# A two-layer streaming encoder: its set-up, the hand-over between layers, and a loop written out

## Chip, cores and metric

One core of a Trainium2 chip. The metric is the device time of one execution in microseconds (us), the median of three runs. Engines by their names in the profile: PE is TensorE (PEld its weight load), DVE VectorE, ACT ScalarE, POOL GpSimd, SP SyncE, which here only issues transfers (SPq; a q marks an engine's queue of instructions).

## What is computed

1024 prompt tokens and 8 x 16 sample tokens, 1152 in all, with 1024 features, pass two layers in f32:

```
h = rmsnorm(x, norm1_g);  z = h @ w_in               # columns split among four groups
x = x + [mla(z) | diff(z) | sgu(z) | gdn(z)] @ w_out
x = x + convffn(rmsnorm(x, norm2_g))                  # 1024 -> 2 x 2816 -> 1024, causal depthwise conv of width 3
...
y = rmsnorm(x, final_g)                               # after both layers
# rmsnorm(x, g) = x * rsqrt(mean(x*x) + eps) * g ;  diff adds a bias from a 32 x 4 table by distance to its scores
```

The caches and states that the layers hand back are outputs too.

## The kernel before

**Layout.** x lies in SBUF as `x[128, KD, TOK]`: KD = 8 tiles k of 128 features, TOK = 1152 tokens in NB = 3 blocks b of BLK = 384. Each f32 product is made as a split product of three fast matmuls: every factor is cut into a high part (rounded to fp32r) and a low part (the rest), and high x high, high x low and low x high are added in PSUM (L264 to L268). So a row tile of h needs a *row* (x times gain times inverse root, VectorE), a *high* (a copy on ScalarE, L677) and a *low* (a subtraction on VectorE for even k, on GpSimd for odd k, L607); they go to `h2[:, 0]` and `h2[:, 1]`. Weights come in tiles of 512 KB into two slots `wf` (L244), get their high on ScalarE (L253) and their low on GpSimd (L261) in three slots `ws`. Semaphores order all this by counts written out by hand; each engine has its own queue in program order.

**Norms.** The squares of a block's 8 tiles are added up to `ss[:, b, :]`; a matmul with a matrix of ones sums them over the partitions into PSUM, `invert_sums` (L582: scale and add, L584; reciprocal, L585) works in place on VectorE, and ScalarE's root (sqrt) puts the inverse root back into `ss[:, b, :]`.

**Stages.** The program is a row of stages. A stage ends when all its engines have come to the end of their part: `clear` has GpSimd clear the stage's semaphores and puts a barrier (L195 to L209). The order is: `start_stage`; then in a hardware loop over the layers (`nc.Fori(0, DEPTH)`, L2767) `diff_stage` (the first product stage), eleven more, the last of them `ffn_stages`, and `clear(lsem)`, a second clear and barrier for the semaphores that live through a layer; then `y_stage`, the output stage.

- `start_stage` (set-up, L2657). SP's queue: the t5 table and its one-hot matrix, x in three transfers of 1536 KB with the constants (695 KB) between the first and the second, gains, the store of the distance table `t5_far` (L2684), two weight tiles, then, when that store has landed, 20 reads of it in shifted form into `fl` (L2690 to L2697), and the copies of layer 1's first two weight tiles and of the next gains into a DRAM buffer `w_next` and `gains`, for each pass of the loop (L2700 to L2704), and, when the bias is there, its two stores (L2706, L2707) and a wait for all of them. TensorE: the table product (L2715), the sums of blocks 0 and 1 (L2718), the flips, f32 matmuls that turn `fl` around (L2722 with 512 columns, two; L2723 with 272). ScalarE squares a whole block at a time (L2731) and takes the roots of blocks 0 and 1 (L2734). VectorE makes the distance table, adds squares over the tiles (L2742), inverts blocks 0 and 1 and copies the bias from PSUM (L2759 to L2763). Block 2's sum is left to the next stage.
- `diff_stage` (L587). `rows(b)` on VectorE makes the 8 rows of a block (L710) and, between them, the even lows; block 0 also holds VectorE's half of the first weight tile's low (L715), GpSimd has the other half (L662). Between block 0 and block 1 stands block 2's inversion. `full` is a ring of 16 row tiles. TensorE takes the units (column tile n, block b) in the order (0,0), (1,0), (0,1), (1,1), (0,2), (1,2), then n = 2 and 3; each is 24 matmuls. The keys, queries and values that come out are stored and stacked later.
- `ffn_stages` (L2063). Up tiles and down tiles are interleaved. A down step adds two down tiles to x in 24 units of 6 matmuls each (`down_unit`), in four PSUM banks; VectorE adds each unit to x (L2325). In the last down step the units go block by block, and while they do ScalarE squares the finished tiles (L2228, L2233), GpSimd adds the squares (L2188), TensorE sums blocks 0 and 1 (L2162), VectorE inverts them behind unit m = 5 of the next block (L2348), and ScalarE takes their roots (L2237). SP loads the next layer's first weights (L2101).
- `y_stage` (L2620). Block 2's sum, inversion and root, 24 rows `yT` (L2651) and six stores (L2631).

## Time and profile before

| what | us |
|---|---|
| median of three runs (lowest, highest) | 3473.15 (3465.68, 3477.53) |
| the profiled execution, its time | 3469.05 |
| its span, first to last instruction | 3467.3 |
| PE busy | 3233.4 |
| DVE busy | 2013.4 |
| ACT busy | 902.0 |
| POOL busy | 895.5 |

The granted TensorE clock is 0.962 of full speed in the mean. A timeline row gives start and duration, the engine with its line, operation and tiles, the count of merged instructions, and in brackets the idle time of the engine before it and what ended that. Most of the span is the two layers, whose stages between the first and the last are not touched by the change.

### The profile page before, as it was taken

To read this page: it belongs to the slowest core of one execution; us is meant where nothing else is said; L and a number is where in the kernel's file an instruction comes from. 1 tells how busy PE (TensorE), PEld (TensorE's weight loads), DVE (VectorE), ACT (ScalarE), POOL (GpSimd) and SP (SyncE) were. 2 spreads that over 40 slices of the span, in tenths; PEclk is the share of its full clock that TensorE was granted. 3 is DMA by queue.
4 is the path that set the end of the run, shared out by engine and by line. 5 is a ranking of instruction groups with operands and counts; after the bars stand their busy time and mean duration, and the time that the engine had idled before them with its cause. 6 is when DMAs were issued, how large, how long until landed. Compare 5 with 4: busy or idle time off the path is not lost. (4 is left out here: it accounts for less than half of the span.)

```text
span 3467.3 us, 57285 instructions
## 1 busy us (share of the span) xinstructions
PE 3233.4 (93%) x23900; PEld 3038.1 (88%) x23900; DVE 2013.4 (58%) x3542; ACT 902.0 (26%) x1650; POOL 895.5 (26%) x786
## 2 busy tenths in 40 slices
PE   5999997889999999999989999879899999999996
PEld 4988975779999999999978898658799999999996
DVE  7396564562656655565566855546437555555556
ACT  3244244233211111111233432532422111111112
POOL 3231110223322222222342312011243222222223
PEclk8999998799999999999999999979899999999998
DMA  6633231101111111111155322320011111111112
GB/s 211 193 96 109 84 111 65 60 18 43 41 43 37 49 37 37 49 37 43 36 176 151 102 77 88 119 93 9 29 41 49 37 37 49 37 43 43 43 43 72
DMA packets 124019, 237.40 MB, mean 68 GB/s; under 512 B 34276, under 2 KB 84708, under 8 KB 120360
## 3 DMA queue, kind: packets, MB, share of 16 engines
q1 hardware_dynamic: 123752, 233.65, 20.8%
q8 instruction: 191, 3.13, 0.4%
q14 instruction: 76, 0.62, 0.1%
HBM read 176.70 MB, written 56.54 MB: 67 GB/s over the span
## 5 line engine op out<-in xcount | busy, mean ns | idle before, releaser
L266 PE MATMUL PS<-h_split,w_split 128*128 128x384 f32 x3072 | 1063.6, 346 | 23.7 <-PEq L203 10.5
L268 PE MATMUL PS<-h_split,w_split 128*128 128x384 f32 x3072 | 1041.2, 339 | 0.0
L267 PE MATMUL PS<-h_split,w_split 128*128 128x384 f32 x3072 | 1036.4, 337 | 0.0
L261 POOL TENSOR_TENSOR w_split<-w_full,w_split 128x1024 fp32r<-128x1024 f32 (+1 forms) x194 | 471.8, 2432 | 962.7 <-ACT w_split L253 962.7
L266 PEld LDWEIGHTS PS<-h_split,w_split 128*128 128x128 f32 x3072 | 581.7, 189 | 41.3 <-issue 25.8
L267 PEld LDWEIGHTS PS<-h_split,w_split 128*128 128x128 f32 x3072 | 581.1, 189 | 2.5
L268 PEld LDWEIGHTS PS<-h_split,w_split 128*128 128x128 f32 x3072 | 580.8, 189 | 0.0
L253 ACT CAST w_split<-w_full 128x1024 fp32r<-128x1024 f32 (+1 forms) x194 | 202.0, 1052 | 1310.5 <-PE PS L268 1168.6
L2325 DVE TENSOR_TENSOR x<-x,PS 128x384 f32<-128x384 f32 x528 | 285.7, 553 | 179.4 <-PE PS L268 177.8
L266 PE MATMUL PS<-ffn_act,w_split 128*128 128x384 f32 x1056 | 368.6, 349 | 8.3 <-POOL w_split L261 7.1
L267 PE MATMUL PS<-ffn_act,w_split 128*128 128x384 f32 x1056 | 357.4, 338 | 0.0
L268 PE MATMUL PS<-ffn_act,w_split 128*128 128x384 f32 x1056 | 356.8, 338 | 0.0
L266 PEld LDWEIGHTS PS<-ffn_act,w_split 128*128 128x128 f32 x1056 | 199.2, 189 | 29.0 <-DVE x L2325 20.6
L2275 DVE TENSOR_TENSOR ffn_row<-PS,square_sums 128x384 f32<-128x384 f32 x176 | 93.4, 551 | 207.9 <-PE PS L268 205.6
L267 PEld LDWEIGHTS PS<-ffn_act,w_split 128*128 128x128 f32 x1056 | 199.4, 189 | 0.5
L268 PEld LDWEIGHTS PS<-ffn_act,w_split 128*128 128x128 f32 x1056 | 199.5, 189 | 0.0
L2296 DVE SCALAR_TENSOR_TENSOR ffn_gate<-ffn_row,par,ffn_gate 128x584 f32<-128x584 f32 x176 | 175.2, 1020 | 1.8
L2279 DVE TENSOR_TENSOR ffn_row<-PS,square_sums 128x256 f32<-128x256 f32 x88 | 37.4, 425 | 235.2 <-PE PS L268 235.2
L2296 DVE SCALAR_TENSOR_TENSOR ffn_up<-ffn_row,par,ffn_up 128x584 f32<-128x584 f32 x176 | 141.5, 844 | 3.0
L2181 POOL COPY ffn_new<-ffn_row 128x2 f32<-128x2 f32 x88 | 17.3, 197 | 477.8 <-DVE ffn_row L2280 477.7
L266 PE MATMUL PS<-o_hi,w_split 128*128 128x384 f32 x384 | 131.2, 342 | 4.3 <-PEq L203 4.3
L1470 ACT ACTIVATE diff_P<-PS,diff_stat 128x128 f32<-128x128 f32 (+7 forms) x128 | 95.8, 748 | 139.6 <-DVE diff_stat L1394 139.4
(388 smaller groups left out, 4903.2 us busy)
## 6 DMA issues: line engine op xcount, KB each, us to landing
w_full<-in_w_up SPq DMA_DIRECT2D x88, 512.0 KB, 3.3
w_full<-in_w_down SPq DMA_DIRECT2D x44, 512.0 KB, 3.3
w_full<-in_w_in SPq DMA_DIRECT2D x38, 512.0 KB, 3.4
kq_keep<-split_rows SPq DMA_DIRECT2D x128, 128.0 KB, 2.4
kq_row<-kq_keep SPq DMA_DIRECT2D x32, 512.0 KB, 4.4
x<-x_keep SPq DMA_DIRECT2D x2, 4608.0 KB, 17.0
w_full<-in_w_out SPq DMA_DIRECT2D x16, 512.0 KB, 3.3
gdn_y<-y_keep SPq DMA_DIRECT2D x2, 3456.0 KB, 11.6
```

The source lines that it names most:

```text
L253: act.copy(ws[:, n % SSLOTS, 0, 0:w], wf[:, n % WSLOTS, 0:w]).then_inc(w_hid, 1)
L261: pool.tensor_tensor(ws[:, n % SSLOTS, 1, 0:w], wf[:, n % WSLOTS, 0:w], ws[:, n % SSLOTS, 0, 0:w].bitcast(F32), ALU.subtract).then_inc(w_l ...
L266: pe.matmul(out, w_hi, a_hi, start=first, stop=False)
L267: pe.matmul(out, w_hi, a_lo, start=False, stop=False)
L268: return pe.matmul(out, w_lo, a_hi, start=False, stop=last)
L1470: act.activation(Pb[:, v % 2, c, 0:n], S(c)[:, 0:n], ACT.Exp, bias=stat[:, 0, v, c:c + 1], accum_out=stat[:, 1, v, c:c + 1]).then_inc(p_do ...
L2181: pool.tensor_copy(new[:, t, 0:pad], row[:, SEQ:SEQ + pad])
L2275: dve.tensor_tensor(row[:, pad + b * BLK:pad + (b + 1) * BLK], src, ss[:, b, :], ALU.mult).then_inc(upf, 1)
L2279: dve.tensor_tensor(row[:, pad + 2 * BLK:pad + SEQ], src[:, 0:rest], ss[:, b, 0:rest], ALU.mult)
L2296: ins = dve.scalar_tensor_tensor(out=acc[:, a:b], in0=row[:, tap + a:tap + b], scalar=w(tap), in1=acc[:, a:b], op0=ALU.mult, op1=ALU.add)
L2325: dve.tensor_tensor(xs, xs, PS[:, 4 + u % 4, 0:BLK], ALU.add).then_inc(added, 1)
```

## The change

The hardware loop becomes a Python loop, so each layer's code stands in the program by itself and can differ; `clear(lsem)` goes into the last stage's clear. In the set-up, x comes as two halves of block 0 on SP's queue and blocks 1 and 2 on ScalarE's; the constants are loaded after the table's store; TensorE sums the squares itself (8 f32 matmuls with ones per block, blocks 1 and 2 behind the flips); only block 0 is inverted, and its 8 rows and highs are made there; the four weight copies and two gain copies inside DRAM go; the two bias copies of the samples move to ScalarE; the bias stores are awaited in the next stage, before its bias load, by a semaphore that lives through the layer. `diff_stage` makes blocks 1 and 2 alone, each behind its own inversion and root, and what is missing of block 0's lows: all 8 in layer 0, four in layer 1. In the last down step of `ffn_stages`, VectorE makes the low of the last weight tile, TensorE begins four units with the tile that is there already, and block 0's rows of the next layer (highs and four lows with them) or of the output are made between block 2's units; in layer 0 block 1's inversion and root are left to `diff_stage`, in layer 1 they come after the units. `y_stage` makes 16 rows instead of 24. The scratch tiles of the set-up lie elsewhere, since h2 is now written there. The diff, cut to its core, with 8 blanks of indentation taken off:

```diff
+next_rows = (at("next_rows_even", [P, KD, BLK], R(24, 32544)), at("next_rows_odd", [P, KD, BLK], R(28)))
+yT = at("yT", [P, KD, TOK], R(8))
+EARLY_LOWS = 4
...
-def stage(*names):
+def stage(*names, also=()):
...
             yield block, sems
-        clear(sems)
+        clear([*sems, *also])
...
+    begun, early = 1, (EARLY_LOWS if l > 0 else 0)
...
+            if b >= begun:
+                eng.wait_ge(hh, nth(b, k))
+            return eng.tensor_tensor(h2[:, 1, k, cols], full(b, k), h2[:, 0, k, cols].bitcast(F32), ALU.subtract)
...
+            sp.wait_ge(hf, KD * len(blocks))
+            if l == 0:
+                sp.wait_ge(bias_kept, 32)
...
+            if l > 0:
+                pe.matmul(PS[:, 7, 0:BLK], ones[:, :], ss[:, NB - 1, :], start=True, stop=True).then_inc(smr, 1)
...
@@ -672,17 +690,19 @@
...
-            highs(0)
+            def root(b, bank):
+                act.wait_ge(rcd, b)
+                act.sqrt(ss[:, b, :], PS[:, bank, 0:BLK]).then_inc(rtd, 1)
...
+            root(1, 3)
             highs(1)
+            root(2, 7)
             highs(2)
             w_high(act, DQK_W + 2)
             act.wait_ge(xa, 16)
...
+            def weight_low():
+                dve.wait_ge(fhi, 1)
+                dve.tensor_tensor(ws[:, 0, 1, 0:HALF_W], wf[:, 0, 0:HALF_W],
+                                  ws[:, 0, 0, 0:HALF_W].bitcast(F32), ALU.subtract).then_inc(flo, 1)
...
-            rows(0)
-            dve.wait_ge(smr, 1)
+            weight_low()
+            for k in range(early, KD, 2):
+                low(dve, 0, k).then_inc(hld, 1)
+            invert_sums(dve, link, PS[:, 3, 0:BLK]).then_inc(rcd, 1)
+            dve.wait_ge(rtd, 1)
+            rows(1)
+            if l > 0:
+                dve.wait_ge(smr, 1)
             invert_sums(dve, link, PS[:, 7, 0:BLK]).then_inc(rcd, 1)
-            rows(1)
-            dve.wait_ge(rtd, 1)
+            dve.wait_ge(rtd, 2)
             rows(2)
             dve.wait_ge(cin, 32)
             for e, (a, c) in enumerate((("lam_q1", "lam_k1"), ("lam_q2", "lam_k2"))):
...
+            sp.dma_start(gnext[:, :], d["final_g"] if final else d["par"][l + 1][:, g_lo:g_hi]).then_inc(gin, 16)
...
+            for i in range(0 if final else WSLOTS):
...
+                sp.dma_start(wf[:, i, 0:KD * P], w_source(l + 1, DQK_W + i)[0]).then_inc(nwi, 16)
...
+            for half in range(2 if final else 0):
+                ks = slice(KD // 2 * half, KD // 2 * (half + 1))
+                sp.wait_ge(nfull, KD // 2 * (half + 1))
+                sp.dma_start(d["o_y"][:, ks, 0:BLK], yT[:, ks, 0:BLK]).then_inc(y_out, 16)
...
+            if n < len(tiles) - 1:
+                w_low(pool, FFN_W + n)
...
+                    first = c * KD * NB
+                    ahead = 4 if c == LAST else 0
+                    pe.wait_ge(w_lod, FFN_W + n + (0 if ahead else 1))
                     pe.wait_ge(alo, 2 * (c + 1))
-                    for u in range(c * KD * NB, (c + 1) * KD * NB):
+                    for u in range(first, first + ahead):
+                        pe.wait_ge(added, u - 3)
+                        half_unit(u, 0)
+                    if ahead:
+                        pe.wait_ge(w_lod, FFN_W + n + 1)
+                    for u in range(first, first + KD * NB):
                         m, b = down_unit(u)
...
+                        if u >= first + ahead:
+                            if u >= 4:
+                                pe.wait_ge(added, u - 3)
+                            half_unit(u, 0)
+                        half_unit(u, 1).then_inc(dnr, 1)
...
+            def next_high(m):
+                act.wait_ge(nfull, m + 1)
+                act.copy(h2[:, 0, m, 0:BLK], next_rows[0][:, m, :]).then_inc(nhigh, 1)
...
-            next_squares(2)
-            next_root(1)
+            for m in next_squares(2):
+                if not final:
+                    next_high(m)
+            if final:
+                next_root(1)
...
+            def last_low():
+                n = W_TILES - 1
+                w = KD * P
+                dve.wait_ge(w_lod, n)
+                dve.wait_ge(w_hid, n + 1)
+                dve.tensor_tensor(ws[:, n % SSLOTS, 1, 0:w], wf[:, n % WSLOTS, 0:w],
+                                  ws[:, n % SSLOTS, 0, 0:w].bitcast(F32), ALU.subtract).then_inc(w_lod, 1)
...
+            def next_row(k):
+                if k == 0:
+                    dve.wait_ge(gin, 16)
+                    dve.wait_ge(nrt, 1)
+                dst = yT[:, k, 0:BLK] if final else next_rows[0][:, k, :]
+                dve.scalar_tensor_tensor(out=dst, in0=x[:, k, 0:BLK], scalar=gnext[:, k:k + 1], in1=ss[:, 0, :],
+                                         op0=ALU.mult, op1=ALU.mult).then_inc(nfull, 1)
...
                     for u in range(c * KD * NB, (c + 1) * KD * NB):
+                        if u == LAST * KD * NB:
+                            last_low()
                         next(conv, None)
                         add(u)
                         m, b = down_unit(u)
-                        if c == LAST and b >= 1 and m == 5:
-                            dve.wait_ge(nrd, b)
-                            invert_sums(dve, link, PS[:, b - 1, 0:BLK]).then_inc(nrc, 1)
+                        if c == LAST and b == 1 and m == 5:
+                            invert_next(0)
+                        if c == LAST and b == 2:
+                            next_row(m)
                     assert next(conv, None) is None
+            if final:
+                invert_next(1)
+            else:
+                for k in range(EARLY_LOWS):
+                    dve.wait_ge(nhigh, k + 1)
+                    dve.tensor_tensor(h2[:, 1, k, 0:BLK], next_rows[0][:, k, :],
+                                      h2[:, 0, k, 0:BLK].bitcast(F32), ALU.subtract)
...
-            for b in range(NB):
...
                 if b == NB - 1:
                     dve.wait_ge(rtd, 1)
                 for k in range(KD):
                     dve.scalar_tensor_tensor(out=yT[:, k, cols], in0=x[:, k, cols], scalar=gnext[:, k:k + 1],
                                              in1=ss[:, b, :], op0=ALU.mult, op1=ALU.mult).then_inc(rows, 1)
-                if b == 0:
-                    dve.wait_ge(smr, 1)
-                    invert_sums(dve, link, PS[:, 7, 0:BLK]).then_inc(rcd, 1)
+                    if b == 1 and k == 3:
+                        dve.wait_ge(smr, 1)
+                        invert_sums(dve, link, PS[:, 7, 0:BLK]).then_inc(rcd, 1)
...
-            for b in range(NB):
-                cols = slice(b * BLK, (b + 1) * BLK)
-                sp.dma_start(x[:, :, cols], d["xT"][:, :, cols]).then_inc(x_in[b], 16)
-                if b == 0:
-                    sp.dma_start(cst[:, :], d["consts"]).then_inc(const_in, 16)
+            for h in range(2):
+                sp.dma_start(x[:, halves_of(h), 0:BLK], d["xT"][:, halves_of(h), 0:BLK]).then_inc(x_in[0][h], 16)
...
             sp.wait_ge(t5_out, 2)
             sp.dma_start(d["t5_far"], t5v[0:HEADS, :]).then_inc(t5_stored, 16)
+            sp.dma_start(cst[:, :], d["consts"]).then_inc(const_in, 16)
             for i in range(WSLOTS):
                 sp.dma_start(wf[:, i, 0:KD * P], w_source(0, DQK_W + i)[0]).then_inc(w_in, 16)
             sp.wait_ge(t5_stored, 16)
...
-            sp.dma_start(d["bias_p"], bias_p[:, :, :]).then_inc(t5_stored, 16)
-            sp.dma_start(d["bias_s"], bias_s[:, :]).then_inc(t5_stored, 16)
-            sp.wait_ge(t5_stored, 48)
+            sp.dma_start(d["bias_p"], bias_p[:, :, :]).then_inc(bias_kept, 16)
+            sp.wait_ge(bias_s_ready, 1)
+            sp.dma_start(d["bias_s"], bias_s[:, :]).then_inc(bias_kept, 16)
...
+                for k in range(KD):
+                    pe.wait_ge(sqr, 2 * b + k // HALF + 1)
+                    mm = pe.matmul(PS[:, SUM_BANK[b], 0:BLK], ones[:, :], sq[:, b % 2, k, :],
+                                   start=(k == 0), stop=(k == KD - 1))
+                mm.then_inc(smr, 1)
...
+            pe.wait_ge(ones_ready, 1)
+            sums(0)
             pe.wait_ge(const_in, 16)
             pe.wait_ge(t5_read, 16 * 20)
             for c in range(2):
                 pe.matmul(PS[:, 1 + c, :], C("flip"), fl[:, 512 * c:512 * c + 512], start=True, stop=True)
-            pe.matmul(PS[:, 3, 0:272], C("flip16"), fl[:, 1024:1296], start=True, stop=True).then_inc(flip_ready, 1)
+            pe.matmul(PS[:, 5, 0:272], C("flip16"), fl[:, 1024:1296], start=True, stop=True).then_inc(flip_ready, 1)
+            sums(1)
+            sums(2)
...
+            def squares(b):
+                cols = slice(b * BLK, (b + 1) * BLK)
+                if b == 2:
+                    act.wait_ge(smr, 1)
+                for h in range(2):
+                    act.wait_ge(x_in[b][h], 16)
+                    act.activation(sq[:, b % 2, halves_of(h), :], x[:, halves_of(h), cols],
+                                   ACT.Square).then_inc(sqr, 1)
+
+            for b in range(1, NB):
+                cols = slice(b * BLK, (b + 1) * BLK)
+                act.dma_start(x[:, :, cols], d["xT"][:, :, cols]).then_inc(x_in[b][0], 16)
+            squares(0)
+            squares(1)
+            act.wait_ge(rcd, 1)
+            act.sqrt(ss[:, 0, :], PS[:, SUM_BANK[0], 0:BLK]).then_inc(rtd, 1)
+            squares(2)
+            for k in range(KD):
+                act.wait_ge(nfull, k + 1)
+                act.copy(h2[:, 0, k, 0:BLK], next_rows[0][:, k, :])
+            act.wait_ge(flip_ready, 1)
+            act.copy(bias_s[:, 0:256], PS[:, 5, 0:256])
+            act.copy(bias_s[:, 256:384].rearrange("p (b i) -> p b i", i=16),
+                     PS[:, 5:6, 256:272].to_broadcast([P, DEC_BATCH, 16])).then_inc(bias_s_ready, 1)
...
+            dve.wait_ge(smr, 1)
+            invert_sums(dve, link, PS[:, SUM_BANK[0], 0:BLK]).then_inc(rcd, 1)
+            dve.wait_ge(w_in, 16 * (WSLOTS + 1))
+            dve.wait_ge(rtd, 1)
+            for k in range(KD):
+                dve.scalar_tensor_tensor(out=next_rows[0][:, k, :], in0=x[:, k, 0:BLK], scalar=gnext[:, k:k + 1],
+                                         in1=ss[:, 0, :], op0=ALU.mult, op1=ALU.mult).then_inc(nfull, 1)
             dve.wait_ge(flip_ready, 1)
             link(dve.tensor_copy(bias_p[:, :, :], PS[:, 1:3, :].rearrange("p a (h c) -> p (a h) c", c=256)))
-            dve.tensor_copy(bias_s[:, 0:256], PS[:, 3, 0:256])
-            dve.tensor_copy(bias_s[:, 256:384].rearrange("p (b i) -> p b i", i=16),
-                            PS[:, 3:4, 256:272].to_broadcast([P, DEC_BATCH, 16])).then_inc(bias_ready, 1)
+            dve.sem_inc(bias_ready, 1)
             dve.tensor_scalar(bias_p[0:64, :, 192:256], bias_p[0:64, :, 192:256], NEG, None,
...
-with nc.Fori(0, DEPTH) as l:
+for l in range(DEPTH):
...
-    clear(lsem)
```

## Rows read from the trace of the kernel before

**Rows 1.** The page: busy time by engine; a group by line with its mean in ns.

```profile
PE 3233.4 (93%) x23900; PEld 3038.1 (88%) x23900; DVE 2013.4 (58%) x3542; ACT 902.0 (26%) x1650; POOL 895.5 (26%) x786
...
L2325 DVE TENSOR_TENSOR x<-x,PS 128x384 f32<-128x384 f32 x528 | 285.7, 553 | 179.4 <-PE PS L268 177.8
```

**Rows 2.** Timeline of the set-up: start, duration (us), engine, line, operation, idle before.

```profile
8.91 2.76 ACT L2731 ACTIVATE sq<-x 128x3072 f32<-128x3072 f32 x1 [6.89 <-DMA x<-in_xT]
11.28 0.50 SPq L2684 DMA_DIRECT2D t_by_distance<-t5v  x1
...
19.07 2.76 ACT L2731 ACTIVATE sq<-x 128x3072 f32<-128x3072 f32 x1 [1.42 <-DMA x<-in_xT]
19.45 1.75 SPq L2690 DMA_DIRECT2D fl<-t_by_distance  x4
...
29.90 3.67 PE L2722 MATMUL PS<-fl,cst 128*128 128x512 f32 x4 [0.97 <-DMA fl<-t_by_distance]
...
33.41 0.62 PE L2723 MATMUL PS<-fl,cst 128*128 128x272 f32 x2
...
39.92 0.43 SPq L2707 DMA_DIRECT2D bias_samples<-bias_s  x1
43.55 0.62 ACT L679 CAST w_split<-w_full 128x512 fp32r<-128x512 f32 x1 [10.88 <-PEq L203]
```

**Rows 3.** Timeline of the first product stage, layer 0, VectorE and GpSimd.

```profile
46.42 1.31 POOL L607 TENSOR_TENSOR h_split<-h_rows,h_split 128x384 fp32r<-128x384 f32 x1
...
46.80 1.34 DVE L607 TENSOR_TENSOR h_split<-h_rows,h_split 128x384 fp32r<-128x384 f32 x1
...
56.69 1.96 DVE L710 SCALAR_TENSOR_TENSOR h_rows<-x,next_gain,square_sums 128x384 f32<-128x384 f32 x3
...
74.04 0.55 DVE L607 TENSOR_TENSOR h_split<-h_rows,h_split 128x384 fp32r<-128x384 f32 x1
```

**Rows 4.** The loop's turn: its timeline, then queue instructions (count, ns min/median/max).

```profile
1739.97 0.99 POOL L2188 TENSOR_TENSOR square_sums<-square_sums,ffn_sq_odd 128x384 f32<-128x384 f32 x1 [1.26 <-ACT ffn_sq_odd L2233]
1741.11 0.99 POOL L2188 TENSOR_TENSOR square_sums<-square_sums,ffn_sq_even 128x384 f32<-128x384 f32 x1
...
1747.18 1.65 PE L636 MATMUL PS<-square_sums,ones 128*128 128x384 f32 x2 [9.87 <-issue]
...
L2767 PEldq COMPARE_BRANCH  x2: 79/1866/3652, 1743.5 to 3446.8; - x2
...
L209 PEldq DRAIN  x26: 672/1678/4143, 29.9 to 3446.9; - x26
```

**Rows 5.** Timeline of the first product stage, layer 1, VectorE's last low.

```profile
1778.18 0.55 DVE L607 TENSOR_TENSOR h_split<-h_rows,h_split 128x384 fp32r<-128x384 f32 x1
```

**Rows 6.** Timeline of the last down step, layer 0, by engine.

```profile
1689.26 1.23 DVE L2315 TENSOR_TENSOR ffn_act<-ffn_up,ffn_act 128x1024 fp32r<-128x1024 f32 x1
...
1705.68 2.34 POOL L261 TENSOR_TENSOR w_split<-w_full,w_split 128x1024 fp32r<-128x1024 f32 x1 [23.84 <-ACT w_split L253]
...
1708.07 0.44 PE L266 MATMUL PS<-ffn_act,w_split 128*128 128x384 f32 x1 [3.55 <-POOL w_split L261]
...
1709.79 0.52 PE L268 MATMUL PS<-ffn_act,w_split 128*128 128x384 f32 x1
...
1722.35 0.81 PE L2162 MATMUL PS<-square_sums,ones 128*128 128x384 f32 x2
...
1731.70 0.49 ACT L2237 ACTIVATE square_sums<-PS 128x384 f32<-128x384 f32 x1
```

**Rows 7.** Timeline of layer 1's end and output stage; then chain that ended last.

```profile
3444.43 0.99 POOL L2188 TENSOR_TENSOR square_sums<-square_sums,ffn_sq_even 128x384 f32<-128x384 f32 x1
3446.82 4.32 DVE L2651 SCALAR_TENSOR_TENSOR yT<-x,next_gain,square_sums 128x384 f32<-128x384 f32 x8 [3.71 <-PEq L203]
...
3451.14 0.49 DVE PS L584
...
3451.65 2.57 DVE PS L585
```

## Prediction before the change was run

> **What bounds the kernel now.** I read the page first: TensorE is busy for 93% of the span [rows 1]. A change elsewhere can only win where TensorE stands still, so I went to the timeline at the places that the diff touches: the set-up (0 to 43.5 us), the first product stage of each layer, the last down step of each layer, the turn of the loop, and the output stage. In the set-up TensorE runs a dozen short matmuls; the stage ends when the last bias store, issued at 39.92, has landed, and the next stage opens at 43.55 [rows 2]. In the first product stage VectorE makes the normalised rows and TensorE waits for them [rows 3, 5]. At the loop's turn no engine works from 1742.1 to 1747.2 [rows 4]. In the last down step TensorE stops for 3.55 us before 1708.07, for a weight half that GpSimd subtracts (2.34) [rows 6].
>
> **Set-up.** Before: add-reduces and two inversions on VectorE, then the bias copies, the stores and the wait for them. After, nothing waits for the stores, so the stage ends with TensorE's queue: table product, eight matmuls of block 0's squares, the three flip matmuls, sixteen matmuls for blocks 1 and 2. Its start is set by the distance table. Before, the table store is issued at 11.28 behind all three x blocks, and SP goes on at 19.45, just after the third block has landed (ScalarE takes it at 19.07) [rows 2]. After, blocks 1 and 2 come from ScalarE's queue and the store stands behind block 0 alone. No row shows two queues at work. The bounds are the landing of the first block as it is now, 8.9, and of all three, 19.0. Between these two 10.2 us went to two blocks of 1536 KB and the constants' 695 KB, so a block needs 4.2, and the first started at 4.7. If the two queues share evenly, block 0 is whole after two blocks' worth: 4.7 + 2 x 4.2 = 13.1. I take that, between the ends. The store lands at 13.5, the twenty reads need the 10.45 us that lie between 19.45 and TensorE's start at 29.90, so the flips start at 23.9, and take 4.1 (29.90 to 34.03) [rows 2]: 28.0. Block 0's eight matmuls lie before that: first half from about 10, second from 14.5. At the low clock two flips of 512 columns take 3.67, so 384 columns take 1.3 to 1.4 each, and all eight are done by 20. Then sixteen: at the high clock half of that, 0.65 each (a single one with its filling takes 0.81 [rows 6]), 10.4; at the low clock 21. The flips raise the clock: after 3.5 us of them, the last, of 272 columns, runs in 0.62 for both records [rows 2]. So 28.0 + 10.4 = 38.4, and with the barrier the next stage opens at 39.3: **-4.2**. Bounds: -8 with the table store at 9, +6 with all sixteen at the low clock. The Trainium skill (DMA: Bandwidth & Descriptors, Issuing engines are not separate DMA queues) speaks against the second queue: transfers of several queues share the same DMA engines and only issue time is saved. By it block 0 lands near the even share and the sum stands; with a path of its own for each queue it would land at 8.9 and the set-up gain 8.
>
> VectorE's new work in this stage (inversion 3.1, eight rows at 0.54 [rows 7]) and ScalarE's eight copies lie under this: sums at 20, root at 24, rows to 28.5, copies to 31, bias copies behind the flips to 31. Their cover is the sixteen matmuls; without it the stage would end near 33. The four weight copies inside DRAM and two gain copies that go had been issued behind the reads and delayed nothing: 0.
>
> **First product stage, layer 0.** Gone: eight rows of block 0 and eight copies. New in front of block 1's rows: its inversion and root; new in front of block 2's: the same. Now VectorE comes to block 1's rows at 56.69, 13.1 after opening, and ends block 2's at 74.6, +31.0 [rows 3]. After: weight half to +1.3, while GpSimd does its own to +2.4; then four lows, each in turn with one of GpSimd's. A low that starts while GpSimd is in one takes 1.34 instead of 0.55 [rows 3], and GpSimd's takes 1.31 [rows 3], so a pair costs 1.3; the fourth low ends at +6.8. Inversion (scaling 0.5 and reciprocal 2.57 [rows 7], 3.1 with the hand-over) +9.9, root and hand-over 0.6: +10.5, which is 2.6 earlier. The rows of both blocks need 17.9 (56.69 to 74.6), and between them now stands a second inversion with its root, 3.7: +32.1. **+1.0** (0 to +2): the second inversion had no place here before. TensorE's next two units end with the last low, so it is on the path.
>
> **Last down step, layer 0.** The last weight half goes to VectorE: 1.23 for 1024 columns, against 2.34 on GpSimd [rows 6]. With the cast's end at 1705.6 it is ready at 1706.9, not 1708.0, and by then four half units of 0.53 are done: 3.2 us ahead. The stop shrinks to 0.5 us, so the low clock that followed (0.52 a matmul at 1709.79) does not come; if it lasts the 3.5 us of the flips, at half the rate, it costs 1.7. But the end isn't TensorE's. Block 0's sum waits for seven GpSimd adds of 1.14 from start to start [rows 4] and is there at 1718.3; its place in TensorE's queue is after twelve units, about the same time; VectorE comes to the inversion two units later and ends it at 1724, ScalarE loads its table and has the root at 1727.4 instead of 1732.2 [rows 6]. From there each unit of block 2 has an add (0.55, [rows 1]), a row (0.54, [rows 7]) and on GpSimd a square add (0.99, [rows 4]); the row and the square add read two SBUF tiles and take turns, 1.5 us a unit against 1.14 to 1.16 now. Eight units: square adds end at 1739.2, then four lows at 0.47 to 0.55: 1741.1, where the stage ends at 1742.1 now. **-1.0**. Bounds -4 (no turns) and +3 (GpSimd twice per row).
>
> **The turn of the loop.** Now: the last add ends at 1742.1, TensorE starts at 1747.2; its branch takes 3.65 of that against 0.08 at the exit [rows 4], where the step from 3445.4 to 3446.8 is 1.4 with two clears [rows 7]. After: no branch, one clear. Taken: 0.9. **-4.2** (-3.5 to -4.5).
>
> **First product stage, layer 1.** Here four of block 0's lows are made and block 2's sum is a matmul at the opening, as now. Weight half, two lows in turn: +4.2; inversion +7.3; rows from +7.9, with the same 17.9 and 3.7 to +29.5. Now they end at 1778.7 [rows 5], +31.4 from 1747.3, and TensorE's fifth unit waits for the low behind them: **-1.9** (-1 to -2.5).
>
> **Last down step, layer 1.** As above without copies and lows, but the second inversion now follows the last row: 1738.2 + 3.1 + 0.6 = 1741.9 on layer 0's scale. **-0.2** (-3 to +3). One clear less: **-0.5**.
>
> **Output stage.** Block 0's eight rows (4.32) [rows 7] are made already and stored before; the inversion stays, sixteen rows stay, the last store stays. **-4.2**.
>
> **Sum.** -4.2 + 1.0 - 1.0 - 4.2 - 1.9 - 0.2 - 0.5 - 4.2 = -15.2. The profiled execution took 3469.05 (span 3467.3): 3453.9. It lies 4.1 below the median of the three runs (3473.15), and these spread over 12; their median less 15.2 is 3458.0. I say 3457.0, between these, nearer the median.
>
> **Rivals.** (a) *The set-up gives nothing*: the sixteen matmuls run at the low clock, or block 0 waits for all of x (store at 19.5, then flips, sums: end 45). For: in the set-up TensorE stands idle before the flips. Against: the last flip matmul is at the high clock. Set-up +2 to +6, total -9 to -5: 3464 to 3468. 0.15. (b) *The rows in the down step cost what they save*: VectorE and GpSimd block each other beyond turns, TensorE stops on its four banks and loses its clock: +3 in each layer, total -8: 3465. For: the 1.34 low. Against: the adds read PSUM and are at 0.55 beside GpSimd throughout. 0.10. (c) *More than forecast*: early table store, TensorE's head start kept to the end: 3447 to 3450. 0.07. (d) *Slower*: the second copy of the code is fetched with a stall at each stage boundary, as at the loop's turn. There are 26 boundaries [rows 4]; it decides from (15.2 + 10.4) / 26 = 1.0 us each, and at 1.5 each gives +39 - 15 = 3497. Against: the first pass is straight code too, and its set-up's end, with the same clear and barrier, goes over into the next stage in the 3.6 us that hold two stores as well [rows 2]. 0.04. The Trainium skill (Runtime: NRT & Kernel Launch, Instruction fetch mechanics) has straight code prefetched and only a taken branch to a page outside the window stalled: by it (d) adds nothing and the turn's gap goes wholly; the branch of 3.65 us agrees. (e) *It does not do what it says*: the loop is unrolled but the gap stays for another reason (5.1 us, all engines): total -11, 3462, at the edge. 0.06, half of it under no change. The forecast: 0.58.
>
> A measurement of this kernel tells 0.3% (10.4 us) from no change. The forecast's own range is 3450 to 3463; with (a), (b) and (c) 3446 to 3468.5. Faster: the forecast, (c), half of (e), and parts of (a) = 0.70; within 0.3%: 0.25; slower: (d) and a down step that loses far more = 0.05.
>
> **What would show it.** Flips starting near 24 and the second stage opening near 39; block 1's rows at +10.5 and +7.9; a TensorE stop of about 0.5 before the last down step and no low clock behind it; the first layer's end to the second's start under 1 us; rows of block 2's units spaced 1.5; first output row of block 1 at the opening of the output stage. The set-up ending behind 43, or units spaced over 2, would make the prediction wrong.

## The result and the profile after

The changed kernel took 3452.88 us (median of 6 runs, 3449.07 to 3458.85) against 3473.36 (6 runs, 3465.68 to 3477.53): ratio 0.9944, 95% interval 0.9933 to 0.9954. Two later sets of runs gave 0.9947 (0.9934 to 0.996) and 0.9961 (0.9948 to 0.9974). By the three ratios the change is worth 13 to 20 us, and the first set lay on the good side. The forecast was 3457.0 with 3446 to 3468.5. The profiled execution took 3453.28, its span is 3451.5.

The page of the changed kernel, first the busy times, then the queues that fetch code (before: 191 packets with 3.13 MB, and 76 with 0.62):

```profile
PE 3243.1 (94%) x23942; PEld 3039.6 (88%) x23942; DVE 2001.9 (58%) x3541; ACT 902.0 (26%) x1655; POOL 887.2 (26%) x782
...
q8 instruction: 190, 3.11, 0.4%
...
q14 instruction: 64, 0.52, 0.1%
```

TensorE is busy for 10 us more than before [rows 1] in a span 16 us shorter (the sums of squares are its work now): what went is idle time. Where, is told by cutting the span at instructions that all kernels share: ScalarE's first cast of a stage, and its last cast of a weight tile in each layer (1704.56 before, 1702.22 after). "Rest" is all that lies between these stretches, code that the diff doesn't touch. A span is given to 0.1 us only, and the output stage, which ends with it, is no finer. All in us; the second and third profile are those of the first experiment, "unrolled" is the kernel before without its loop, told below.

| stretch | before | after | again | third | unrolled | forecast | measured |
|---|---|---|---|---|---|---|---|
| set-up, to the next stage's first cast | 43.55 | 42.48 | 42.49 | 41.55 | 43.22 | -4.2 | -1.4 |
| first product stage, layer 0 | 90.45 | 89.84 | 89.76 | 89.93 | 89.86 | +1.0 | -0.6 |
| last cast of layer 0 to layer 1's first | 42.75 | 36.55 | 36.57 | 36.56 | 38.75 | -1.0 - 4.2 | -6.2 |
| first product stage, layer 1 | 89.96 | 86.87 | 87.63 | 86.90 | 90.96 | -1.9 | -2.8 |
| last cast of layer 1 to the first output row | 38.86 | 37.29 | 37.29 | 37.30 | 38.91 | -0.2 - 0.5 | -1.6 |
| output stage | 20.48 | 15.96 | 15.91 | 15.98 | 20.54 | -4.2 | -4.5 |
| sum | 326.05 | 308.99 | 309.65 | 308.22 | 322.24 | -15.2 | -17.1 |
| rest | 3141.25 | 3142.51 | 3145.65 | 3145.08 | 3144.96 | 0 | |

"Measured" is the mean of the three profiles less before. It agrees with the three ratios, whose mean of 0.9951 is -17.1 us of 3473.

The timeline of the set-up after, which answers to [rows 2] (start, duration, engine, line, operation, idle before), and one line of the DMA view, ScalarE's first transfer (KB, us from issue to landing):

```profile
7.67 0.32 SPq L2769 DMA_DIRECT2D t_by_distance<-t5v  x1
...
11.24 1.48 ACT L2819 ACTIVATE sq<-x 128x1536 f32<-128x1536 f32 x1 [7.83 <-DMA x<-in_xT]
12.86 7.91 PE L2795 MATMUL PS<-sq,ones 128*128 128x384 f32 x16 [6.45 <-ACT sq L2819]
15.53 4.23 ACT L2819 ACTIVATE sq<-x 128x1536 f32<-128x1536 f32 x3 [2.81 <-DMA x<-in_xT]
...
26.62 3.75 PE L2806 MATMUL PS<-fl,cst 128*128 128x512 f32 x4 [5.85 <-DMA fl<-t_by_distance]
...
31.07 10.74 PE L2795 MATMUL PS<-sq,ones 128*128 128x384 f32 x32
...
42.48 0.62 ACT L696 CAST w_split<-w_full 128x512 fp32r<-128x512 f32 x1 [10.63 <-PEq L205]
```

```profile
x<-in_xT ACTq DMA_DIRECT2D x1, 1536.0 KB, 8.5
```

Block 1's transfer, issued at 0.74 on ScalarE's queue, had landed at 9.2. Block 0, on SP's queue, came later: ScalarE could take its halves at 11.24 and 15.53. The table store, issued at 7.67 behind them, let SP go on at 16.24. The flips start 10.4 behind that, as forecast, but at 26.62 and not at 23.9; sixteen sums of 10.74 end at 41.8. TensorE stands idle for 5.85 before the flips, and behind that its granted clock is at the lower level (0.50, 1.2 GHz, in the windows from 26 to 31), so the flips run at half speed. In the third profile the clock is back sooner (0.82 from 29 to 31), which makes that set-up's 0.9 less.

The last down step and the turn after, which answer to [rows 4, 6]:

```profile
1702.22 1.05 ACT L255 CAST w_split<-w_full 128x1024 fp32r<-128x1024 f32 x1 [15.17 <-PE PS L270]
1703.72 1.23 DVE L2387 TENSOR_TENSOR w_split<-w_full,w_split 128x1024 fp32r<-128x1024 f32 x1 [0.95 <-ACT w_split L255]
1705.00 0.44 PE L268 MATMUL PS<-ffn_act,w_split 128*128 128x384 f32 x1 [0.74 <-DVE w_split L2387]
...
1725.04 0.49 ACT L2283 ACTIVATE square_sums<-PS 128x384 f32<-128x384 f32 x1
...
1729.17 0.90 DVE L2399 SCALAR_TENSOR_TENSOR next_rows_even<-x,next_gain,square_sums 128x384 f32<-128x384 f32 x1
...
1735.10 2.75 DVE L2433 TENSOR_TENSOR h_split<-next_rows_even,h_split 128x384 fp32r<-128x384 f32 x4
...
1738.77 0.62 ACT L696 CAST w_split<-w_full 128x512 fp32r<-128x512 f32 x1 [3.04 <-PEq L205]
```

TensorE waits 0.74 for the weight half where it waited 3.55. Block 0's root comes 22.8 after the cast (27.1 before). A row takes 0.90 and the rows follow each other at 1.28. The lows end at 1737.85; 0.92 later the next layer opens, where 5.2 lay between. So of the -6.2 of this stretch the turn is -4.3 and the step itself -1.9.

The output stage after (its first rows, then the rest), which answers to [rows 7]:

```profile
3433.98 0.49 ACT L2283 ACTIVATE square_sums<-PS 128x384 f32<-128x384 f32 x1 [3.36 <-DVE PS L587]
3435.54 2.21 DVE L2734 SCALAR_TENSOR_TENSOR yT<-x,next_gain,square_sums 128x384 f32<-128x384 f32 x4 [1.60 <-PEq L205]
...
3440.73 6.35 DVE L2734 SCALAR_TENSOR_TENSOR yT<-x,next_gain,square_sums 128x384 f32<-128x384 f32 x12
```

Sixteen rows instead of 24; but ahead of the stage ScalarE stands 3.36 waiting for the second inversion, which now follows the last row.

### The profile page after: what moved, and what is told of

Its sections match the earlier page's. It is cut to its first block and busy times, and to the rows that moved or that the text cites. A ratio compares the mean times of both kernels' runs of the same rounds, so it can differ in the third digit from the quotient of the medians.

```text
span 3451.5 us, 56818 instructions
## 1 busy us (share of the span) xinstructions
PE 3243.1 (94%) x23942; PEld 3039.6 (88%) x23942; DVE 2001.9 (58%) x3541; ACT 902.0 (26%) x1655; POOL 887.2 (26%) x782
## 3 DMA queue, kind: packets, MB, share of 16 engines
q1 hardware_dynamic: 121096, 227.35, 20.3%
## 5 line engine op out<-in xcount | busy, mean ns | idle before, releaser
L2334 DVE TENSOR_TENSOR ffn_row<-PS,square_sums 128x256 f32<-128x256 f32 x88 | 37.3, 424 | 235.4 <-PE PS L270 235.4
```

What stands on the lines that cost most here:

```text
L2334: dve.tensor_tensor(row[:, pad + 2 * BLK:pad + SEQ], src[:, 0:rest], ss[:, b, 0:rest], ALU.mult)
```

## The experiments

**The same kernel again, twice.** In the first profile the second layer's attention-and-delta stage, which the diff doesn't touch, was 3.2 us longer than before. Is that the change?

> The changed kernel, unaltered, profiled a second time. In its first profile the second layer's attention-and-delta stage gave back 3.2 us of what had been won before it: 205.4 us between the stages' first casts against 202.2 in the kernel before, most of it in one wait of TensorE for GpSimd's q_stack copy, whose transfer took 5.5 us from issue to use against 4.1. Theory A: chance of one execution, a transfer that came late once; then this profile has that stage at 202 to 203 us, and its span is 3 us shorter, near 3448.5. Theory B: the change causes it (another code path or another phase of the loads in the second pass), then it is at 205 again with the same wait. Time 3450 to 3456 by both.

> The changed kernel once more, beside the three that follow. All theories: 3450 to 3459. It gives the middle of the kernel a third profile: if the second layer's attention-and-delta stage is at 203.8 to 205.4 us again, as in the five unrolled profiles so far, while the first layer's has been between 199.8 and 205.2, the give-back is no chance of one execution; at 200 to 203 it is.

Measured: 3457.24 us (3450.49 to 3461.03, 6 runs) and 3458.12 (3455.07 to 3461.5, 5 runs). That stage took 202.15 before and 205.37, 204.80, 202.31 after; over all fourteen profiles it took 201.2 to 205.5, and its copy in layer 0, which is the same code in every one of them, 199.8 to 205.2. The whole rest took 3141.3 to 3150.9. So the give-back is put down to chance (theory A). The profile of before has the shortest rest of all, and the median of its runs is 4.3 above that profile; with only one profile of that kernel it can't be excluded that the change has a small part in it. A difference of two spans is good to some 5 us only. The cut stretches repeat far better: in these three profiles within 0.02 us the two last steps, 0.1 the output stage, 0.2 and 0.8 the product stages, 1.0 the set-up. Over all the runs below that leave a stretch's code as it is, the product stages spread more, 89.02 to 90.39 in layer 0 and 86.87 to 88.00 in layer 1, and the set-up takes 41.41 to 42.49. What moves the rest was not found. Short stretches of a lower granted clock stand at other places in each profile, but their number doesn't follow the length (the stage took 199.8 with one such stretch and 202.5 with one too). This stays open.

**The loop alone.** The kernel before, with one line changed:

```diff
-        with nc.Fori(0, DEPTH) as l:
+        for l in range(DEPTH):
```

> The kernel before with one edit: the loop over the layers is a plain loop of the building program, so the second layer's code follows the first's without a branch; the clearing of the long-lived semaphores stays. Theory A (the forecast): the 5.1 us at the turn are the branch and what it fetches; the gap from the last add to the next stage's first instruction falls to 0.9 plus a second clear of about 0.5, so 1.4; -3.7 us, near 3469.5 against the median of 3473.2, and no other gap between stages grows. Rival (the loop gap stays): the gap is the barrier of all engines and stays at 5, time unchanged. Rival (code fetch): each of the second layer's 13 or so boundaries is longer by 1 us or more, 3480 or over.

Measured: 3470.4 us (3459.83 to 3477.05, 11 runs) against 3474.51, ratio 0.9988 (0.9977 to 0.9998). The stretch with the turn fell from 42.75 to 38.75: -4.0, a little more than the 3.7 expected. Between the last work of layer 0 and the opening of layer 1 lie 1.19 instead of 5.2. Of the other stretches only the second product stage is longer by more than 0.1, by 1.0, and after the change this stage varies by as much between profiles. The spans are equal (3467.2, 3467.3) only since this profile's rest is 3.7 longer; the medians say -4.1. The gap was the jump: the rival that it stays is out, and so is the slower rival of a stall of 1 us or more at every boundary, which would have made the kernel longer. The code queues bear it out: this kernel's fetch 189 packets with 3.10 MB and 65 with 0.53, no more than the loop's. The Trainium skill (Runtime: NRT & Kernel Launch, Instruction fetch mechanics) had the stall on the taken jump alone; the runs agree.

**The set-up: later transfers.** ScalarE issues blocks 1 and 2 of x when half of block 0 is there.

```diff
+                    act.wait_ge(x_in[0][0], 16)
                     for b in range(1, NB):
```

> The changed kernel, but ScalarE issues the two transfers of blocks 1 and 2 of x only when the first half of block 0 has landed. Theory A (the transfers of both queues share the same bandwidth, so block 0 was late by the bytes of the others, and the table store behind it): block 0's second half lands near 9 instead of 15.5, the table store near 9.7 instead of 16.2, the twenty reads and the flips follow 10.4 later, at 20 instead of 26.6, and the next stage opens at 36 instead of 42.5: -6.5 us. Theory B (the store or its reads wait for something else, or the later transfers hold up the reads instead): the flips stay at 24 to 27 and the stage opens at 40 to 43.

Measured: 3457.72 us (5 runs), 0.9954 (0.9941 to 0.9967). The store has landed at 8.76 instead of 16.24 and ScalarE squares both halves of block 0 from 9.39 without a wait, as theory A has it. But the twenty reads, issued from 8.76 to 18.6, now take 5.3 to 8.8 us to land (1.5 to 4.8 before), and the flips start at 24.21: theory B for the end. The stage opens at 40.23, 1.2 to 2.3 earlier than in the nine profiles with the changed kernel's own set-up. The timeline of SP, then of TensorE:

```profile
6.19 0.32 SPq L2769 DMA_DIRECT2D t_by_distance<-t5v  x1
...
8.76 2.67 SPq L2776 DMA_DIRECT2D fl<-t_by_distance  x4
...
24.21 3.75 PE L2806 MATMUL PS<-fl,cst 128*128 128x512 f32 x4 [5.40 <-DMA fl<-t_by_distance]
```

Block 0 was late by the bytes of the others; taken out there, these bytes delay the reads.

**The set-up: block 1's sums before the flips.**

```diff
                     sums(0)
+                    sums(1)
                     pe.wait_ge(const_in, 16)
...
-                    sums(1)
                     sums(2)
```

> The changed kernel, but TensorE sums block 1's squares before the flip matmuls instead of behind them, in the 5.9 us that it stood idle waiting for the table's reads. Theory A (the sixteen matmuls of blocks 1 and 2 are on the path that ends the set-up, the cover before the flips is free): eight of them leave the tail, 5.4 us, and they run from 20.8 to 26.1 at the high clock, so the flips start at 26.6 as now and take 3.7 or less; the next stage opens at 37 instead of 42.5: -5.4 us. Rival (the eight run at the low clock, 1.0 us each, to 28.9): the flips start 2.3 later; -3 us. If something else ends the stage (the bias stores' issue, the casts of block 0) it opens at 40 or later.

Measured: 3452.04 us (3445.49 to 3454.09, 5 runs), 0.9929 (0.9917 to 0.9942). The stage opens at 34.77, 7.7 earlier than in the first profile, more than expected. TensorE's timeline:

```profile
12.82 12.28 PE L2795 MATMUL PS<-sq,ones 128*128 128x384 f32 x32 [6.24 <-ACT sq L2819]
26.53 1.96 PE L2807 MATMUL PS<-fl,cst 128*128 128x512 f32 x4 [1.43 <-DMA fl<-t_by_distance]
28.32 0.62 PE L2808 MATMUL PS<-fl,cst 128*128 128x272 f32 x2
28.78 5.32 PE L2795 MATMUL PS<-sq,ones 128*128 128x384 f32 x16
```

The flips start where they did, yet need 2.25 to the next operation instead of 4.45: TensorE had stood for 1.43 and not for 5.85, and the clock stayed at its upper level (1.00 in the windows from 20 to 34). So the idle time before the flips cost twice, 5.4 for the sums behind them and 2.2 by the clock (1.5 in the third profile, where the clock rose sooner).

**The set-up: all of x on one queue, in order**, together with the early sums.

```diff
-                    for h in range(2):
-                        sp.dma_start(x[:, halves_of(h), 0:BLK], ...)
...
+                    for h in range(2):
+                        act.dma_start(x[:, halves_of(h), 0:BLK], ...)
                     for b in range(1, NB):
```

> The kernel with block 1's sums before the flips, and all of x on ScalarE's queue in order (block 0's halves, then blocks 1 and 2), while SP's queue holds only the table, its store, the reads, the gain, the constants and the weights. Theory A (each queue works in order; block 0 and the table store were late because ScalarE's queue got about twice the bandwidth of SP's, with block 1 landing at 9.2 before block 0): block 0's halves land near 6 and 8.5, the store near 9.7 instead of 16.2, the last read is issued at 19 and the flips start at 21 to 22, with sixteen matmuls of squares before them; they take 2.6 and the last eight 5.4; the next stage opens at 30 to 32 instead of 34.8 (with the early sums alone) and 42.5. Theory B (the reads wait for all the bytes in flight, whichever queue they are on, as with the later start, where they took 8.6 us to landing): flips not before 23.5, the stage opens at 32.5 to 34. If the store is late again (16), it opens at 34.8. Time: 3445 to 3452.

Measured: 3450.07 us (3447.07 to 3452.79, 5 runs), 0.993 (0.9917 to 0.9944). Block 0's halves came at 5.75 and 7.95, and sixteen sums were done at 20.5. But the store, issued at 9.12, held SP until 13.56, and the reads behind it took 4.6 to 7.4 to land (the medians of their three groups); the flips start at 25.37 behind 4.86 of idling and need 3.94 to the next operation, and the stage opens at 35.31: no gain over the early sums alone. Theory A fell on the store, theory B is near. In none of the three orders do the flips, which wait for the last read, start before 24.2. The two versions beat the kernel before and, by the medians, the changed one by 1 to 8 us; by the stretches they take 6 to 8 us less in the set-up.

**The weight half back on GpSimd, no head start**, in both layers, run twice.

```diff
-                    if n < len(tiles) - 1:
-                        w_low(pool, FFN_W + n)
+                    w_low(pool, FFN_W + n)
...
-                            ahead = 4 if c == LAST else 0
+                            ahead = 0
...
-                                if u == LAST * KD * NB:
-                                    last_low()
```

> The changed kernel, but the last weight half is subtracted by GpSimd again and TensorE starts no half units ahead of it, in both layers. Theory A (the forecast): the half is ready 1.1 us later, the 3.2 us of the head start are lost and a low clock follows (1.7); but the step's end hangs on block 0's sum and then on the row and square-add pairs of 1.28 a unit, so of these 6 us at most 1 to 2 us per layer reach the end: +2 to +4 in all. Rival B (TensorE is what the adds wait for all along): +5 to +6 per layer, 3463 or more. Rival C (nothing of it reaches the end): both last down steps end within 0.5 us of now, time unchanged.

> The last weight half back on GpSimd and no head start, a second time. The first profile had 3.1 us more in the first layer and 4.2 more in the second, 7.3 in all, while the medians differed by 11. Theory A (7.3 is the price and the rest is what executions differ by): the median is 6 to 9 us above the unaltered kernel's run on the same chip, and the profile again shows 3.1 and 4.2. Theory B (the later phase costs more elsewhere): 10 or more again, with a stage outside the down steps longer in the profile.

Measured: 3466.75 us (11 runs), 0.9984 (0.9975 to 0.9993), then 3464.65 (9 runs), 0.998 (0.997 to 0.9989), 6.5 above the unaltered kernel on the same chip. The last step of layer 0 takes 39.35 both times instead of 36.56, that of layer 1 41.59 and 40.40 instead of 37.29: 5.9 to 7.1. My expectation of 2 to 4 was too low. The second run's theory A holds for the time; its steps are 2.8 and 3.1 longer, not 3.1 and 4.2 again.

**The half on VectorE, but no head start.** Only `ahead = 0` of the edit above.

> The changed kernel with VectorE subtracting the last weight half, but without TensorE's four half units ahead of it. Theory A (each of the two edits gives about its share of the earlier start): the first add comes 2 us later than now and block 0's root too, so about +2 in the first layer and +2 to +3 in the second, +4 to +5 in all, the rest of the 7.3 us being the 1.1 us by which GpSimd is slower. Rival B (only the low matters: 1.1 us earlier and no low clock behind it): within 1 us of now. Rival C (the head start is everything): +7.

Measured: 3463.27 us (8 runs), 0.9971 (0.9959 to 0.9983), against 0.9961 for the unaltered kernel beside it. The steps take 40.01 and 40.58: +3.5 and +3.3, close to rival C's sum (the head start is everything). In layer 0 this is even worse by 0.7 than with GpSimd's slower half, and the reason is in the clock. The first matmul behind the stop in layer 0 and the windows around it (length, PE busy, then the other engines; the granted clock is the third column from the end), first for VectorE's half without a head start, then for GpSimd's in the second of its two runs:

```profile
1706.12 0.69 PE L268 MATMUL PS<-ffn_act,w_split 128*128 128x384 f32 x1 [2.81 <-DVE w_split L2387]
```

```profile
1705.34:1707.34 2.00, 1.22 (x4) 1.22 (x5) 0.72 (x1) 0.00 (x0) 0.00 (x0) 0.69 0.22 47
1707.34:1709.34 2.00, 2.00 (x8) 2.00 (x7) 0.56 (x1) 0.30 (x1) 0.00 (x0) 0.50 0.81 223
```

```profile
1712.41 0.45 PE L268 MATMUL PS<-ffn_act,w_split 128*128 128x384 f32 x1 [3.55 <-POOL w_split L263]
```

```profile
1710.90:1712.90 2.00, 0.49 (x3) 0.49 (x4) 0.00 (x0) 0.00 (x0) 1.46 (x1) 1.00 0.00 0
1712.90:1714.90 2.00, 2.00 (x13) 2.00 (x12) 0.63 (x2) 0.52 (x1) 0.00 (x0) 1.00 0.80 158
```

Behind the stop of 2.81 the clock fell to its lower level (0.50: 1.2 GHz), behind this one of 3.55 it did not, and before the change, behind one of 3.55, it did [rows 6]. Layer 1 shows the same: low behind 2.46 here, low in one of GpSimd's two runs and not in the other, which is the 1.2 us between their 41.59 and 40.40. So rival C's cause is not shown. With these 1.2 taken as the clock's price in each layer, the head start is worth 2.3 and 2.1, theory A's sizes. VectorE's half is worth 1.0 in layer 1, where a run of either kind fell to the low clock (41.59 and 40.58), and some 0.5 in layer 0 with the same 1.2 taken off. Theory A had left the clock out.

With the head start, stops of 0.71 to 0.74 in layer 0 and 0.36 to 0.39 in layer 1 are left, and in no profile of these did the clock fall there.

**Block 0's rows of layer 1 back in the product stage.** The output's rows stay moved.

```diff
-            begun, early = 1, (EARLY_LOWS if l > 0 else 0)
+            begun, early = (1 if l == 0 else 0), 0
...
-                                if c == LAST and b == 2:
+                                if final and c == LAST and b == 2:
                                     next_row(m)
```

with `rows(0)` and `highs(0)` called in the stage, and the copies and lows in the down step gone.

> The changed kernel, but block 0's rows of the second layer, their copies and their four lows are made again in that layer's first product stage and not in the last down step of the first layer; the output's rows stay where the change put them. Theory A (the forecast, with the sizes seen): the rows cost 0.14 us a unit in the down step (1.28 against 1.14), so that step ends about 1 to 1.5 earlier, and the product stage gets eight rows and lows in front, about 8.4 less the 4.2 that the early lows take there now, so the rows of block 1 start at +12 instead of +7.8; sum +3 to +4. Rival B (moved rows cost what they save): within 1 us of now. By theory A the rows of block 1 start 12 us after the stage's first cast, by B the down step ends 4 us earlier.

Measured: 3460.46 us (5 runs), 0.9961 (0.9947 to 0.9975). The down step takes 33.11 instead of 36.56, the product stage 94.37 instead of 87.1; block 1's rows start at +14.4, not +12. Net +3.8 by the stretches, as theory A says, but with both parts larger than expected. The times don't tell it: the ratio is that of the third profile's runs of the unaltered kernel. The down step's rows and lows cost 3.4. The next run, without the lows, takes 1.8 of this away; so the rows themselves cost 1.7, and by as much GpSimd's last square add comes later with them.

**None of the four lows at the end of the down step.** `EARLY_LOWS = 0`.

> The changed kernel with none of block 0's lows made at the end of the first layer's last down step (four are now). Theory A: the down step ends 2.7 us earlier and VectorE's lows in the next stage, two more in turn with GpSimd's, take 2.6 more before block 1's inversion; the rows of block 1 start at +10.4 instead of +7.8 and the sum is within 0.5 us. Rival B (the barrier is set by GpSimd's or TensorE's last work and not by the lows): the down step ends less than 1 us earlier, +2 us in all.

Measured: 3458.45 us (6 runs), 0.9961 (0.9948 to 0.9974). The down step takes 34.80, -1.8, the product stage 90.30, +3.2, rows of block 1 at +10.4. Between the theories: the four lows are worth 1.4 us, less than a run can tell and little more than the product stage varies by; the end moved by 1.8 and not by their 2.75, since the last square add ends 1.8 before the last low does (1736.03 and 1737.85 in the profile of after).

**Block 0's output rows back in the output stage.**

```diff
-                                if c == LAST and b == 2:
+                                if not final and c == LAST and b == 2:
                                     next_row(m)
...
-                    for b in range(1, NB):
+                    for b in range(NB):
```

> The changed kernel, but block 0's output rows are made and stored in the output stage as before the change. Theory A (forecast): VectorE makes 24 rows instead of 16 there, 4.3 us more, and the last down step gets 0.1 us a unit back, 1 us: +3.3 to +4.2. Rival B (the output stage ends with the last store's landing and the stores are what counts, or the down step was slowed by as much): within 1 us of now.

Measured: 3456.64 us (5 runs), 0.995 (0.9936 to 0.9963). The first output row, first of this kernel, then of the one without the four lows, which has the rows in the down step as the changed kernel:

```profile
3434.56 2.21 DVE L2730 SCALAR_TENSOR_TENSOR yT<-x,next_gain,square_sums 128x384 f32<-128x384 f32 x4 [1.60 <-PEq L205]
```

```profile
3443.75 2.21 DVE L2734 SCALAR_TENSOR_TENSOR yT<-x,next_gain,square_sums 128x384 f32<-128x384 f32 x4 [1.59 <-PEq L205]
```

From the layer's last weight cast that is 33.39 in this kernel and 37.30 in the other; the output stage takes 20.3 instead of 16.0. So +4.3 in the stage and -3.9 in front of it: rival B. The move of the output rows gains 0.4 us. What the 3.9 consist of is told by VectorE's reciprocal of the second inversion and GpSimd's last square add, in the changed kernel's first profile (cast at 3398.25), then in this one (cast at 3401.17):

```profile
3430.70 1.02 POOL L2233 TENSOR_TENSOR square_sums<-square_sums,ffn_sq_even 128x384 f32<-128x384 f32 x1 [0.24 <-ACT ffn_sq_even L2278]
3431.38 2.57 DVE L587 RECIPROCAL PS<-PS 128x384 f32<-128x384 f32 x1
```

```profile
3430.40 2.57 DVE L587 RECIPROCAL PS<-PS 128x384 f32<-128x384 f32 x1
3431.95 0.99 POOL L2229 TENSOR_TENSOR square_sums<-square_sums,ffn_sq_even 128x384 f32<-128x384 f32 x1
```

Without the rows the inversion, though it stands behind the last unit here too, ends with GpSimd's last add, 31.8 after the cast. With them GpSimd's last add ends 1.7 later and the inversion 3.9 later, 2.2 past it.

## Why the prediction was right, and where it was not

The total was right, 3457.0 against 3452.9, 3457.2 and 3458.1, and its sum of -15.2 against -17.1. Part of that is luck: the set-up gave 2.8 less than its term and the others together 4.7 more. Of the parts, one failed and several were off in size.

**Set-up, forecast -4.2, measured -1.1, -1.1 and -2.0: the step that failed** is "If the two queues share evenly, block 0 is whole after two blocks' worth", at 13.1. ScalarE's queue, issued 0.9 earlier, had moved its first 1536 KB at 9.2, SP's queue the same bytes at 15.5. The store landed 2.7 later than forecast and the flips started 2.7 later; flips and sums took what was forecast, within 0.7. The bytes do share one path, as the later start and the single queue show from both sides. The Trainium skill (DMA: Bandwidth & Descriptors, Issuing engines are not separate DMA queues) says that much, and the runs agree. The even split was my own choice. The other omission is larger: I had TensorE idle before the flips in my own working, noted it under rival (a), and didn't ask what it costs. The early sums price it at 7.7.

**First product stage, layer 0, forecast +1.0, measured -0.6.** Block 1's rows start at +10.4 (forecast +10.5). The two sets of rows take 8.5 each, not 17.9 together: that figure came from [rows 3], where the first three rows of each set met a subtraction on GpSimd and took 1.96 and 2.42, against 1.68 after. Block 2's rows end at +31.0 (+32.1), which is where they ended before; the -0.6 is no more than this stage varies by. A mis-sized term.

**Last down step, layer 0, forecast -1.0; the turn, -4.2; measured -1.9 and -4.3.** The loop alone gives 4.0, the clear that goes with it the rest of the turn. The block 0 root was forecast at 1727.4 on the scale of before, 22.8 after the cast, and came at 22.8. A unit with a row takes 1.28 and not 1.5; over eight units 1.8 too much, of which 0.9 reached the end. The stop before the step and the clock behind it were as told (0.74, no low stretch). What the text played down is the head start: it wrote "the end isn't TensorE's", while taking the head start away puts the root 3.5 later (26.27 after the cast) and costs 3.5 in this step, some 1.2 of it by the clock, more than the step gained.

**First product stage, layer 1, forecast -1.9, measured -2.3 to -3.1.** Rows from +7.8 (forecast +7.9); the same 1 us of rows as in layer 0.

**Layer 1's end, forecast -0.7, and the output stage, -4.2; measured -1.6 and -4.5.** The step's path came as told: the second root is there 36.2 after the cast (37.3 in the text's working, where the step before ended at 37.5), a little earlier since the units follow closer. What the terms hide is that two prices of some 3.5 us cancel in it. The head start, with the half that goes with it, is worth 3.1 to 4.3 there, and the output rows cost 3.9. So the 4.2 of the rows are real in the output stage, but are paid again in front of it; without this move the kernel would be 0.4 slower. The text had the wait ("the second inversion now follows the last row") but didn't price it as the rows' own.

**The rivals.** (a) came true in part: the set-up gave a third of its term, by neither of the ways that (a) names. (b) fell for layer 1's rows, which gain 3.8 by the stretches, and is nearly true of the output's, which gain 0.4. (c) was not reached by a median of the changed kernel (3449.07 is its lowest run). (d) and (e) fell with the unrolled loop.

## What to carry to other kernels

Cut a trace at instructions that both kernels share and compare stretches, several profiles of each; two spans alone hid a gain of 4 us behind an untouched rest that varied by 10. Where an engine idles ahead of a burst of work, price moving work into the gap before anything else, and count the clock behind it too. A piece of work that moves under cover takes a place there: look for what loses its cover in turn, as the second inversion did, and take the moved piece out alone before calling it a gain. A run that takes one cause away can also change the clock; compare the clock before putting the whole difference down to the cause.

## What the runs showed of the hardware that was not expected

Two queues that load at once do not share evenly: the one issued 0.9 us earlier moved 1536 KB by 9.2 us, the other by 15.5. The share is not explained here: the second queue's block also came as two transfers behind 64 KB of another. Small reads that share the time with large transfers land late, even with most of the bytes on the other queue: 5.3 to 8.8 us against 1.5 to 4.8. And the granted clock's answer to a stop of 3.55 us before the same work differs from one execution to the next, at a price of 1.2 us: it stayed up in three of four such steps with GpSimd's half and fell in all four of the kernel before and its unrolled copy. It fell behind 2.81 and 2.46, and no low stretch came after 0.36 to 0.74 and 1.43 us.
